# Convolution branch: taps half by half from the b projections on, its norm beside the v projections, its last products inside attention steps

**Profile.** How to read it: one execution, slowest core, us unless ns; L and a number is a source line. 1 busy time by engine, 2 the same in 40 slices (tenths; PEclk the granted TensorE clock), 3 DMA queues, 4 the chain that set the end, 5 groups by cost and what they waited for, 6 DMA issues and landing times. The chain is left out here.

```text
span 2539.0 us, 32489 instructions
## 1 busy us (share of the span) xinstructions
PE 2296.5 (90%) x11252; PEld 1807.1 (71%) x11252; DVE 1444.4 (57%) x2235; ACT 1142.5 (45%) x1778; POOL 477.3 (19%) x494
## 2 busy tenths in 40 slices
PE   7999777798999993999999998997999999998996
PEld 4777454684677772777877886876777877886875
DVE  4177777525677775457427775354467327775344
ACT  5222256422556654556453444235566443444234
POOL 1047333211223323211230000002211220000000
PEclk9999889899999996999999999998999999999998
DMA  6200210014799977111110003012111120003021
GB/s 195 96 34 1 74 59 1 9 44 152 285 397 387 356 295 271 36 34 34 34 45 21 11 34 133 34 51 101 40 29 34 34 54 20 3 34 133 34 75 67
DMA packets 148415, 239.73 MB, mean 94 GB/s; under 512 B 45232, under 2 KB 101808, under 8 KB 136368
## 3 DMA queue, kind: packets, MB, share of 16 engines
q1 hardware_dynamic: 138304, 221.07, 24.8%
q0 software_dynamic: 8928, 16.80, 1.8%
q10 hardware_dynamic: 1040, 0.00, 0.0%
HBM read 212.13 MB, written 41.42 MB: 100 GB/s over the span
## 5 line engine op out<-in xcount | busy, mean ns | idle before, releaser
L106 PE MATMUL ps<-WT_lo,HT_hi 128*128 128x512 f32 x832 | 327.6, 394 | 0.0
L107 PE MATMUL ps<-HT_hi,WF_lo 128*128 128x512 f32 x800 | 314.1, 393 | 0.0
L105 PE MATMUL ps<-HT_hi,WU_hi 128*128 128x512 f32 x704 | 285.0, 405 | 17.0 <-DVE H_lo L2254 12.9
L106 PE MATMUL ps<-H_lo,WU_hi 128*128 128x512 f32 x704 | 277.1, 394 | 0.0
L105 PE MATMUL ps<-W_hi,HT_hi 128*128 128x512 f32 x512 | 204.4, 399 | 8.8 <-DVE MIX_lo L2400 5.9
L973 POOL TENSOR_TENSOR WF_lo<-WF,WU_hi 128x1024 fp32r<-128x1024 f32 x44 | 116.0, 2635 | 466.0 <-ACT WU_hi L1224 466.0
L107 PE MATMUL ps<-W_hi,MIX_lo 128*128 128x512 f32 x512 | 201.9, 394 | 0.0
L106 PEld LDWEIGHTS ps<-WT_lo,HT_hi 128*128 128x128 f32 x832 | 158.8, 191 | 31.9
L107 PEld LDWEIGHTS ps<-HT_hi,WF_lo 128*128 128x128 f32 x800 | 151.9, 190 | 32.6
L1399 ACT ACTIVATE xn<-ps,sm 128x1024 f32<-128x1024 f32 x64 | 71.5, 1117 | 221.9 <-DVE sm L2416 221.9
L105 PEld LDWEIGHTS ps<-HT_hi,WU_hi 128*128 128x128 f32 x704 | 133.9, 190 | 50.5 <-DVE H_lo L2254 14.0
(11 more groups left out here) (448 smaller groups left out, 5598.6 us busy)
## 6 DMA issues: line engine op xcount, KB each, us to landing
WT<-in_w_gate SPq DMA_DIRECT2D x31, 1024.0 KB, 7.0
WT<-in_w_up SPq DMA_DIRECT2D x31, 1024.0 KB, 10.1
MIX<-in_w_down SPq DMA_DIRECT2D x31, 1024.0 KB
WF<-in_w_in SPq DMA_DIRECT2D x48, 512.0 KB, 3.9
WT<-in_w_out SPq DMA_DIRECT2D x6, 2048.0 KB, 8.0
H<-in_x SPq DMA_DIRECT2D x16, 512.0 KB, 8.5
h_dram<-H SPq DMA_DIRECT2D x16, 512.0 KB, 3.1
H<-h_dram SPq DMA_DIRECT2D x16, 512.0 KB, 11.1
```

What stands on the lines that cost most here:

```text
L105: pe.matmul(o, lh, rh, start=(i == 0), stop=False)
L106: pe.matmul(o, lh, rl, start=False, stop=False)
L107: mm = pe.matmul(o, ll, rh, start=False, stop=(i == last))
```

**Timings so far.**

| what | before |
| --- | --- |
| median of 3 runs | 2538.44 us |
| profiled execution: time, span | 2540.82 us, 2539.0 us |
| busy: TensorE, VectorE, ScalarE, GpSimd | 90%, 57%, 45%, 19% of the span |
| last v block evicted, begins at | 273.12 us |
| first scores of the attention, begin at | 315.25 us |

**Reference program.**

```python
z = h @ w_in[l]
a_val, a_gate, p_in, q, k, v = jnp.split(z, splits, axis=-1)   # 256, 256, 256, 512, 512, 512
# convolution branch
u = a_val * jax.nn.sigmoid(a_gate)
y = depthwise_conv(u, w_dw, taps=31, causal) + b_dw            # 256 channels, 1024 tokens
y = jax.nn.silu(layer_norm(y, ln_g, ln_b))                     # over the 256 channels
y_conv = y @ w_pw + b_pw
# pooling branch: d = windowed mean - input
y_pool = einsum("bsc,cd->bsd", d, w_pool[gi]) * scale          # per group
# attention: 4 heads, two softmax maps each, blocks of 128 queries
a = p[:, :, 0] - lam * p[:, :, 1]
o = einsum("bhqk,bhkd->bhqd", a, vb)
x = x + concatenate([y_conv, y_pool, y_attn]) @ w_out[l]
```

**Modification.** The taps run over one half of the channels first, then over the other. 6, 12 and 18 passes are done behind the weight parts of the b units 3, 4 and 5, 20 ahead of the q weights' parts, 2 more after each of the first 15 q and k blocks, and the last 12 behind the k blocks. The sums over the channels are issued behind the fifth v block and the sums of squares behind the seventh, with ScalarE's share of the norm between its evictions of v. The square root and VectorE's reciprocal become a logarithm and an exponential on ScalarE. The pooling products move into the attention's steps 3 and 5 and the pointwise products into steps 9 and 11, two results in each, evicted ahead of ScalarE's other work of that step; the scores of the next step wait for these evictions.

```diff
-        r_cv = MXf[:, 0:1024]
+        r_cv = xn[:, 1, :]
+        LN_SUMS, LN_SQUARES, POOLED, POINTWISE = 2 * NT + 4, 2 * NT + 6, (3, 5), (9, 11)
+        EARLY = (6, 12, 18, 20)
 # ScalarE, in the loop over the 24 blocks of q, k and v
+                if n == LN_SUMS + 1:
+                    for half in range(2):
+                        act.wait_ge(ln_dve, half + 1)
+                        for c in range(2):
+                            sq = act.activation(sq_cv[:, c, half * HALF:(half + 1) * HALF], y_cv[:, c, half * HALF:(half + 1) * HALF], ACT.Square)
+                        sq.then_inc(ln_act, 1)
+                if n == LN_SQUARES + 1:
+                    for half in range(2):
+                        act.wait_ge(ln_pe, half + 3)
+                        act.activation(r_cv[:, half * HALF:(half + 1) * HALF], bank(6 + half), ACT.Ln, scale=1.0 / 256, bias=eps[:, 0:1]).then_inc(ln_act, 1)
+                    act.wait_ge(ln_act, 4)
+                    act.activation(r_cv, r_cv, ACT.Exp, scale=-0.5).then_inc(ln_act, 1)
...
+            def pooled(i):
+                c, half = i // 2, i % 2
+                act.wait_ge(pl_ready, i + 1)
+                act.activation(MIX[:, 2 + c, half * HALF:(half + 1) * HALF], bank(1 + 2 * half), ACT.Copy, scale=vec1[:, V_PS + c:V_PS + c + 1]).then_inc(pl_evac, 1)
...
             for g in range(NB + 3):
+                for i in (0, 1):
+                    if g in POOLED:
+                        pooled(2 * POOLED.index(g) + i)
+                    if g in POINTWISE:
+                        pointwise(2 * POINTWISE.index(g) + i)
 # TensorE, in the loop over the 24 blocks
+                if n == LN_SUMS:
+                    pe.wait_ge(cv_dve, 1)
+                    for half in range(2):
+                        accumulate(pe, bank(4 + half), [(ones[:, :], y_cv[:, c, half * HALF:(half + 1) * HALF]) for c in range(2)]).then_inc(ln_pe, 1)
+                if n == LN_SQUARES:
+                    for half in range(2):
+                        pe.wait_ge(ln_act, half + 1)
+                        accumulate(pe, bank(6 + half), [(ones[:, :], sq_cv[:, c, half * HALF:(half + 1) * HALF]) for c in range(2)]).then_inc(ln_pe, 1)
...
             for g in range(NB + 5):
                 if g < NB:
...
+                    if g - 1 in POOLED:
+                        pe.wait_ge(pl_evac, 2 * POOLED.index(g - 1) + 2)
+                    if g - 1 in POINTWISE:
+                        pe.wait_ge(pw_evac, 2 * POINTWISE.index(g - 1) + 2)
...
                     mm.then_inc(s_ready, 1)
+                    for i in (0, 1):
+                        if g in POOLED:
+                            pooled(2 * POOLED.index(g) + i)
+                        if g in POINTWISE:
+                            pointwise(2 * POINTWISE.index(g) + i)
 # VectorE
+            PASSES = [(c, j) for c in range(2) for j in range(TAPS)]
...
                     for u in range(3, 6):
                         b_lo(dve, u)
+                        convolve(EARLY[u - 3])
+            convolve(EARLY[3])
...
-                        convolve(5 * (n + 1) // 4)
+                        convolve(EARLY[3] + 2 * (n + 1))
...
-            convolve(TAPS)
+            convolve(len(PASSES))
...
-                dve.wait_ge(ln_act, half + 3)
-                chain.link(dve.reciprocal(r_cv[:, hs], r_cv[:, hs]))
+                dve.wait_ge(ln_act, 5)
```

More of the change, by code:

```diff
@@ L1101, in _, with pointwise @@
                 si.then_inc(ln_act, 1)
[L1102 to L1105, removed]
-            for g in range(NB + 3):
+            def pooled(i):
+                c, half = i // 2, i % 2
+                act.wait_ge(pl_ready, i + 1)
+                act.activation(MIX[:, 2 + c, half * HALF:(half + 1) * HALF], bank(1 + 2 * half), ACT.Copy, scale=vec1[:, V_PS + c:V_PS + c + 1]).then_inc(pl_evac, 1)
+            def pointwise(i):
+                half, m = i // 2, i % 2
+                act.wait_ge(pw_ready, i + 1)
+                act.activation(MIX[:, m, half * HALF:(half + 1) * HALF], bank(1 + 2 * m), ACT.Identity, bias=vec1[:, V_PB + m:V_PB + m + 1]).then_inc(pw_evac, 1)
+            for g in range(NB + 3):
+                for i in (0, 1):
[3 more added lines that the diff above has]
+                        pointwise(2 * POINTWISE.index(g) + i)
                 if 2 <= g < NB + 2:
@@ L1511, in _ @@
             pe.wait_ge(c_evac, 3 * NT)
             pe.wait_ge(c_tev, 2 * NT)
[L1514 to L1531, removed]
@@ L1534, in _, with pooled, pointwise @@
-            pe.wait_ge(pw_evac, 4)
+            def pooled(i):
+                c, half = i // 2, i % 2
+                if i == 0:
+                    pe.wait_ge(pool_d, 1)
+                    pe.wait_ge(pw_in, 80)
+                pe.matmul(bank(1 + 2 * half), pwb[:, c, :], p_pad[:, c, PADP + half * HALF:PADP + (half + 1) * HALF], start=True, stop=True).then_inc(pl_ready, 1)
+            def pointwise(i):
+                half, m = i // 2, i % 2
+                pe.wait_ge(ln_act, half + 6)
+                accumulate(pe, bank(1 + 2 * m), [(cpw[:, c, m * P:(m + 1) * P], y_cv[:, c, half * HALF:(half + 1) * HALF]) for c in range(2)]).then_inc(pw_ready, 1)
@@ L1935, in _, with convolve @@
             dve.sem_inc(lam_e, 1)
+            PASSES = [(c, j) for c in range(2) for j in range(TAPS)]
+            done = 0
+            def convolve(last):
+                nonlocal done
+                while done < min(last, len(PASSES)):
+                    c, j = PASSES[done]
+                    w = vec1[:, V_CW + TAPS * c + j:V_CW + TAPS * c + j + 1]
+                    uu = u_pad[:, c, j:j + S]
+                    if j == 0:
+                        for half in range(2):
+                            dve.wait_ge(b_evac[half], 3 * c + 2)
+                        o = dve.tensor_scalar(y_cv[:, c, :], uu, w, vec1[:, V_CB + c:V_CB + c + 1], ALU.mult, ALU.add)
+                    else:
+                        o = dve.scalar_tensor_tensor(out=y_cv[:, c, :], in0=uu, scalar=w, in1=y_cv[:, c, :], op0=ALU.mult, op1=ALU.add)
+                    chain.link(o)
+                    done += 1
             for c in range(2):
@@ L1943, in _ @@
                 if c == 0:
+                    dve.wait_ge(padded, 3)
                     for u in range(3, 6):
                         b_lo(dve, u)
+                        convolve(EARLY[u - 3])
+            convolve(EARLY[3])
             for k in range(KD):
@@ L1950, in _ @@
             chain.link(dve.tensor_scalar(lam4[:, 4:5], lam4[:, 4:5], LAM_INIT, -1.0, ALU.add, ALU.mult))
[L1951 to L1967, removed]
             for n in range(2 * NT + 2):
```

**Predicted.** It took TensorE to be bound by the projections until the last v block, then everything to wait for the convolution. Terms -17 - 4 + 2 + 8, about -11 us, gave 2527.5 us, range 2517 to 2537.

**Effect.** Run time stayed within half a per cent, down by 0.44%.

| what | before | after |
| --- | --- | --- |
| median, same series of 6 runs each | 2537.02 us (2532.73 to 2538.6) | 2525.21 us (2524.12 to 2528.36) |
| profiled execution: time, span | 2540.82 us, 2539.0 us | 2526.22 us, 2524.4 us |
| last v block's eviction begins | 273.12 us | 292.74 us |
| the attention's first exponential begins | 318.86 us | 303.89 us |
| the output projection's first product begins | 480.39 us | 465.81 us |

The ratio is 0.9956, with a 95% interval of 0.9944 to 0.9968: 11.8 us faster by the medians, 14.6 by the two profiled spans. The profiled execution before (2540.82 us) lies above the highest of its series, so the medians measure the gain and the profiles show where it arises. The forecast was 2527.5 us, faster.

A forecast was written before the change was run, and what follows sets the result against it.

The forecast's parts named there:

- The stretch ahead of the attention is what moves: Between the last v block (273.12 us) and the attention's first exponential (318.86) lie 45.7 us, which the change attacks.
- The sums stall TensorE about 8 us: Behind the fifth v block, ending near 256.5 us, TensorE waits about 8 us for the taps, ending near 264.5.
- the end of the last 12 passes: The 12 tap passes left behind the k blocks, begun at 241 us, end near 264.5 while GpSimd pools.
- Sums and squares cost 5.6 and up to 3.8 us on TensorE: Among the v blocks, sums cost 5.6 us and squares 3.4 to 3.8; the last v block comes some 17 later, near 290.
- Logarithm, exponential, scaling and SiLU take 11 us: Behind the last v block these take an estimated 11 us, so the attention's first exponential falls near 302 us.
- Even taps give back most of the 4.1 us: Evenly spread tap passes recover most of TensorE's 4.1 us wait for the normed rows; counted as -4 us.
- the late passes in the b projections cost 2: Tap passes in the b projections delay an eviction of u, costing about 2 us.
- The first exponential comes 17 us earlier: The attention's first exponential falls near 302 us, 17 us earlier than before; counted as -17 us.
- The moved products leave 8 us exposed in the attention: Inside four attention steps, 12 products and 8 evictions cost 12 to 17 us, of which 8 are exposed.
- the sum: The forecast's terms over the whole kernel, -17 - 4 + 2 + 8, give about -11 us.

**Why the forecast held, and where its terms did not.**

The main cause of the gain: the convolution's last products no longer stand ahead of the attention, and 20 tap passes run in the b projections (VectorE was busy 9.9 of the 40 us from 80 to 120 us before, 34.5 after). With the products alone put back ahead of the attention the kernel took 2536.9 us, the time before; so the taps' and the norm's new places together gain nothing without that move. With the taps alone put back in their old places it took 2550.8 us, 25.6 over the whole change, since the sums beside the v blocks then wait 32.7 us for them. What the early taps are worth with the norm behind the v blocks no run shows. The stretch from the last v block to the attention's first exponential shrank from 45.7 to 11.2 us, and the output projection started 14.6 us earlier in the profile; the medians differ by 11.8.

Not the whole change gains. With the norm alone put back behind the v blocks the kernel took 2506.7 us, 18.5 less than with it beside them. The sums stand in TensorE's order ahead of three v blocks and wait 11.4 us for the taps; the v blocks ended 19.95 us earlier in that kernel and its tail was only 5.5 us longer.

Step by step:

- *The stretch ahead of the attention is what moves, and taps, norm and products fill it.* That stretch did shrink, but a good part of it only moved in among the v blocks, whose last came 19.6 us later.
- *The sums stall TensorE about 8 us behind the fifth v block.* The wait was forecast, its size was not: 11.4 us. The step that failed was the end of the last 12 passes, put at 23.5 us after their start by adding the counts of neighbouring stretches (6, 4 and 3 passes in 25.0 us). A pass that crosses a boundary is counted on both sides: only 11 passes start in these 25.0 us. Read by their starts, the 12 passes took 26.9 us in the kernel before, and 27.0 after. Without GpSimd's windowed means beside them they took 15.8 us, and the wait was 0.3.
- *Sums and squares cost 5.6 and up to 3.8 us on TensorE, the last v block comes near 290.* 5.4 and 3.6, and 292.7.
- *Logarithm, exponential, scaling and SiLU take 11 us up to the first exponential.* 11.15.
- *Even taps give back most of the 4.1 us that TensorE waited for normed q and k rows, the late passes in the b projections cost 2.* The wait fell to 0.4, and was 4.9 with the taps put back; 2.0 us of waiting for the late evictions of u, the taps' input, appeared.
- *The first exponential comes 17 us earlier, with 4 and 2 for the two terms above 19 in all.* The forecast's own terms make it 17.7 (45.7 less 17 and 11), and 19.7 in all. It came 15.0 earlier: the stall was 3.4 us longer, and at 66 to 70 us, ahead of the change, a lower granted clock made this profile 1.4 us late (below).
- *The moved products leave 8 us exposed in the attention.* This step failed by the most. The attention took 161.5 us before and 161.9 after. Without the products it took 159.2, so they cost 2.7 us there, all of it at the query blocks 4, 9 and 11 (2.9), near which they stand. The loop has room for them: TensorE waited some 44 of its 161.5 us before, mostly for VectorE's maxima of the scores. The other 2.3 us go with a higher granted clock, 0.90 to 1.00 against 0.69 to 0.86 in the early steps, which is there without the products too. In three other kernels that keep the products inside, the attention took 161.8, 162.8 and 164.1 us.

So two terms missed with opposite signs: the gain ahead of the attention was put 4 us too large, and the cost inside it 7.6 us too large. By the profiles the change gained 14.6 us where the sum said 11. That the medians, 11.8 us apart, come so near the sum is luck in part.

Of GpSimd and VectorE: the Trainium skill, "SBUF — State Buffer", section "Who interferes with whom", states that a VectorE instruction with two SBUF inputs contends with a GpSimd instruction that reads SBUF, and that the port pair which the two engines share is an exclusive lock. The traces agree: a tap pass reads u and y from SBUF and takes 1.28 us alone and up to 3.30 beside the means, whose operations read SBUF too.

What stays open: why the clock in the attention's early steps was higher than before, in one profile of each kernel.

**What to carry to other kernels.**

Work that another engine has to finish belongs in an in-order engine's program only behind the point where it is surely finished: sums placed ahead of three v blocks held them 11.4 us, while behind them they would not have waited at all. Moving small products into a loop whose engine often waits was cheap here (12 products and 8 evictions for 2.7 us, against 13.7 ahead of the loop). Long VectorE work is best moved to where both VectorE and GpSimd are idle: a tap pass took 1.3 us in the b projections and up to 3.3 beside GpSimd's means. And count instructions by their starts: stretches that share a boundary count what crosses it twice.

**What the runs showed of the hardware that was not expected.**

VectorE's 128x1024 fp32 passes took 27.0 us for 12 beside GpSimd's elementwise work and 15.8 without it, a factor of 1.7, in the same place of the same program.

The same pause can leave TensorE's clock up or down. In the b projections TensorE waits 2.33 us for an eviction, before and after, with the same work ahead of it. From 66 to 70 us the granted clock was then 1.00 in the kernel before, and 0.57 after, between full speed and the lower level of 1.2 GHz. That cost about 1.6 us: from the end of the pause to ScalarE's next eviction are 16.62 us before and 18.26 after. The five other kernels, with the same pause, had 0.58 to 0.75. With one profile of each kernel, whether this goes by the kernel or by the execution stays open. Before, then after (busy times by engine, then the clock):

```profile
66.00:70.00 4.00, 4.00 (x19) 3.31 (x18) 0.00 (x0) 0.00 (x0) 0.00 (x0) 1.00 0.03 7
```

```profile
66.00:70.00 4.00, 4.00 (x12) 3.12 (x11) 0.00 (x0) 0.00 (x0) 0.00 (x0) 0.57 0.03 5
```

A logarithm followed by an exponential cost two table loads on ScalarE, at 293.35 and 295.93 us, 1.28 us each. The Trainium skill, "ScalarE: Activation LUTs", section "Table sets: the hidden batching unit", has one load for that pair, since one set holds both functions. This trace shows two, and the measurement decides: that order of calls did not by itself save the second load.
